# A two-layer hybrid decoder trunk: first mixer's join by 512 tokens with later squares, and a reordered end of the state-space scan

## The edit

At the join, norms of the second half are done by 512 tokens: `half_norm` does the post-norm and the next sums of one block, and `pre_h` of that block comes before the other block's `half_norm`. `about(0)` no longer squares each output as it is evicted; `about_sums` squares them on ScalarE after `abin_v(1)`, and post-norm and sums of `(1, 0)` and `(2, 0)` go by blocks too. Half of the normed products of one block (`share`) are scaled by VectorE in place of ScalarE. In the last of the four scan blocks, the outputs of the two halves `q` use two pairs of PSUM banks, each half is written to HBM by itself, and the loads of `load_g` are issued after the second write; the scan's states are copied in two pieces. The first output block of `wout(5, 0)` comes before the gated unit, and the sums of `(5, 0)` are added up by GpSimd in a part of the weight ring.

```diff
--- before.py
+++ after.py
@@ -567,7 +567,7 @@
         sq_n = [0]
 
         PRE_CHAIN = ()
-        POST_CHAIN = ((0, 0), (0, 1), (2, 0), (2, 1), (3, 0), (3, 1), (5, 1))
+        POST_CHAIN = ((5, 0), (0, 0), (0, 1), (2, 0), (2, 1), (3, 0), (3, 1), (5, 1))
 
         def stat_to(chain, i, acc, n=512):
             if chain and i == 0:
@@ -607,10 +607,13 @@
             act(r, PS(6 + nn), AF.Ln, bias=EPS)
             act(r, r, AF.Exp, scale=-0.5, cls=-2)
 
-        def pre_h(s, p, nn, yb=None):
+        def pre_h(s, p, nn, yb=None, share=False):
             r = RS.f(4096 + nn * 2048, [[1, 512]])
             for k in range(8):
                 tt(y_at(k, nn, yb=yb), x_at(k, p * HS + nn * 512), r, ALU.mult, cls=ncls[0])
+                if share and k % 2:
+                    ts(h_at(p, k, nn * 512), y_at(k, nn, yb=yb), gsc(s, k), modc(s, k), ALU.mult, ALU.add, cls=0)
+                    continue
                 act(h_at(p, k, nn * 512), y_at(k, nn, yb=yb), AF.Identity, bias=modc(s, k), scale=gsc(s, k), cls=ncls[0])
 
         def post_norm(s, p, perm=False, store=False, yb=None, blocks=((0, 512, 0), (512, 512, 1))):
@@ -634,10 +637,15 @@
                         dma("sp", d_out[k * 128:(k + 1) * 128, p * HS + t:p * HS + t + n], xv, ("out", p), 0, 512 * n,
                             writes=[("out", (k * 8 + p * 4 + t // 256) * GRAN, (k * 8 + p * 4 + (t + n) // 256) * GRAN)])
 
-        def evac(bank, j, nn, chain=False, yb=None, on_act=False):
+        def half_norm(s, p, s2, p2, nn, yb=None):
+            post_norm(s, p, yb=yb, blocks=((nn * 512, 512, nn),))
+            pre_stats(s2, p2, nn)
+            pre_rstd(nn)
+
+        def evac(bank, j, nn, chain=False, yb=None, on_act=False, sums=None):
             y = y_at(j, nn, yb=yb)
             act(y, PS(bank), AF.Copy, cls=0)
-            acc = RS.f(nn * 2048, [[1, 512]])
+            acc = (sums or RS).f((16384 if sums else 0) + nn * 2048, [[1, 512]])
             q = stat_to(chain, j, acc)
             if on_act:
                 act(q, PS(bank), AF.Square, cls=0)
@@ -677,10 +685,10 @@
                     tt(u_at(m, nn), PS(pb), u_at(m, nn), ALU.mult, cls=0)
                 mod_feed(feed)
 
-        def wout(s, p, feed, each=None, mid=None):
+        def wout(s, p, feed, each=None, mid=None, js=range(8), sums=None):
             l, sub, _ = ORDER[s]
             f = 0 if sub == 0 else 1
-            for j in range(8):
+            for j in js:
                 base = (j % 2) * 2
                 for half in range(2):
                     slot = ring_load(d_wout[l, f, j, :, half * 1408:(half + 1) * 1408], 1408)
@@ -691,7 +699,7 @@
                     if mid is not None and half == 0:
                         mid(j * 2, 2 - base)
                 for nn in range(2):
-                    evac(base + nn, j, nn, (s, p) in POST_CHAIN)
+                    evac(base + nn, j, nn, (s, p) in POST_CHAIN, sums=sums)
                 if each is not None:
                     each(j, [len(P.ops) - 2])
                 if mid is not None:
@@ -1053,8 +1061,19 @@
                 for nn in range(2):
                     for k in range(8):
                         mm(PS(base + nn), rb(a_slot[0], k * 256 + (j % 2) * 128), yc(p, k, nn * 512), start=(k == 0), stop=(k == 7))
-                    evac(base + nn, j, nn, yb=yb, on_act=True)
+                    if p:
+                        evac(base + nn, j, nn, yb=yb, on_act=True)
+                    else:
+                        act(y_at(j, nn, yb=yb), PS(base + nn), AF.Copy, cls=0)
                 mod_feed(feed)
+
+        def about_sums(yb):
+            for nn in range(2):
+                for j in range(8):
+                    sq_n[0] += 1
+                    q = SQ.b((sq_n[0] % 2) * 1024, [[1, 512]])
+                    act(q, y_at(j, nn, yb=yb), AF.Square)
+                    mm(PS(4 + nn), ones, q, start=(j == 0), stop=(j == 7), cls=-1)
 
         o_T, o_B, o_C, o_At = 0, 4096, 8192, 12288
         o_tmp, o_xb, o_u8 = 16384, 20480, 24576
@@ -1151,8 +1170,9 @@
                     d = 1 << lev
                     level(lev, 3 * d - 1, 2 * d - 1, (128 - d) // (2 * d))
                 cp(X.b(o_xb, [[256, 8], [128, 2]]), CST.f(o_carry + blk * 32, [[1, 8], [32, 2]]))
-                for im in range(2):
-                    act(X.b(o_xb + im * 256 + 2, [[256, 8], [1, 127]]), X.f(xo + im * 32, [[1, 8], [16, 127]]), AF.Copy)
+                for q in range(2):
+                    for im in range(2):
+                        act(X.b(o_xb + q * 2048 + im * 256 + 2, [[256, 4], [1, 127]]), X.f(xo + im * 32 + q * 16, [[1, 4], [16, 127]]), AF.Copy)
                 if p == 0:
                     cp(CST.f(o_carry + blk * 32, [[32, 2], [1, 8]]), X.f(xo + 127 * 64, [[8, 2], [1, 8]]))
 
@@ -1160,18 +1180,26 @@
                 dma("sp", HT.b(o_T, [[1, 2048]]), Td[:, blk * 2048:(blk + 1) * 2048], "tt", bat(), 524288, reads=[("Td", 0, 8 * GRAN)])
                 dma("sp", HT.b(o_C, [[1, 2048]]), Cd[:, blk * 2048:(blk + 1) * 2048], "tc", bat(), 524288, reads=[("Cd", blk * 2 * GRAN, (blk * 2 + 2) * GRAN)])
                 ys = (blk % 2) * 8192
+                top = blk == 3
+                late = 9000.0 if top and p == 0 else SLACK
                 for q in range(2):
                     for i in range(4):
                         for g2 in range(2):
                             gl = (q * 4 + i) * 2 + g2
-                            o = PS(7 - g2, i * 128, [[1, 128]])
+                            o = PS(7 - g2 - 2 * (top and q), i * 128, [[1, 128]])
                             p0 = g2 * 64
-                            mm(o, HT.b(o_T + gl * 256, [[1, 128]]), u8(blk, gl), start=True, stop=False, cls=-1)
+                            mm(o, HT.b(o_T + gl * 256, [[1, 128]]), u8(blk, gl), start=True, stop=False, cls=-1, slack=late)
                             for im in range(2):
                                 mm(o, HT.b(o_C + (gl // 2) * 512 + im * 256, [[1, 128]], p0, 64), X.b(o_xb + (gl // 2) * 512 + im * 256, [[1, 128]], p0, 64),
-                                   start=False, stop=(im == 1), cls=-1)
+                                   start=False, stop=(im == 1), cls=-1, slack=late)
                     for g2 in range(2):
-                        act(X.b(ys + (q * 8 + g2) * 256, [[256, 4], [1, 128]]), PS(7 - g2), AF.Gelu_apprx_tanh)
+                        act(X.b(ys + (q * 8 + g2) * 256, [[256, 4], [1, 128]]), PS(7 - g2 - 2 * (top and q)), AF.Gelu_apprx_tanh)
+                    if top:
+                        dma("sp", yv[:, blk * 2 + q, :], X.b(ys + q * 2048, [[1, 1024]]), ("yl", q), bat(), 262144,
+                            writes=[("Yd%d" % p, (blk * 2 + q) * GRAN, (blk * 2 + q + 1) * GRAN)])
+                        y_end[0] = len(P.ops) - 1
+                if top:
+                    return
                 dma("sp", yv[:, blk * 2:(blk + 1) * 2, :], X.b(ys, [[1024, 2], [1, 1024]]), ("yd", blk % 2), bat(), 524288,
                     writes=[("Yd%d" % p, blk * 2 * GRAN, (blk * 2 + 2) * GRAN)])
 
@@ -1184,11 +1212,14 @@
                 scan(blk)
                 yphase(blk)
 
+        y_end = [0]
+
         def load_g(p):
             gv = Yd[p].rearrange("(m j q) c -> m q j c", j=8, q=128)
             for k in range(8):
                 dma("sp", H[0].b(k * 2048, [[128, 8], [1, 128]]), gv[k], ("g", k), bat(), 262144,
                     reads=[("Yd%d" % p, k * GRAN, (k + 1) * GRAN)])
+                P.ops[-1]["order"].add(y_end[0])
 
         def glu(yb, each=None, chain=False):
             for j2 in range(8):
@@ -1243,20 +1274,26 @@
         wout(0, 1, 1.5, mid=mid)
         mixer0_copy()
         ncls[0] = 0
-        post_norm(0, 1)
-        pre_norm(1, 1)
+        mod_need(1, "a")
+        for nn in range(2):
+            half_norm(0, 1, 1, 1, nn)
+            pre_h(1, 1, nn)
         ncls[0] = 1
         reload(0, range(4))
         about(0, U, 1.0)
         reload(0, range(4, 8))
         abin_v(1, range(8))
-        post_norm(1, 0, yb=U)
+        about_sums(U)
+        mod_need(2, "a")
+        for nn in range(2):
+            half_norm(1, 0, 2, 0, nn, yb=U)
         abin_u(1, range(4))
         for g in range(4):
             for nn in range(2):
                 pool_mm(1, g, nn, Y.f(16384 + g * 4096 + nn * 2048, [[1, 512]]))
         H.reverse()
-        pre_norm(2, 0, yb=U)
+        pre_h(2, 0, 0, yb=U, share=True)
+        pre_h(2, 0, 1, yb=U)
         v_norm(1)
         for m in range(NM):
             win(2, 0, 1.0, m, m + 1)
@@ -1297,11 +1334,12 @@
         pre_norm(5, 0)
         s5(1)
         win(5, 0, 1.0)
+        wout(5, 0, 0.0, js=range(1), sums=RING)
         load_g(1)
         glu(X, chain=True)
         post_norm(4, 1, perm=True, yb=X)
         pre_norm(5, 1, yb=X)
-        wout(5, 0, 0.0, lambda j, a: reload(0, [j], a))
+        wout(5, 0, 0.0, lambda j, a: reload(0, [0, 1] if j == 1 else [j], a), js=range(1, 8), sums=RING)
         post_norm(5, 0, store=True)
```

## The program it belongs to

```python
def rmsnorm(x, g):
    return x * lax.rsqrt(jnp.mean(x * x, axis=-1, keepdims=True) + EPS) * g

def sublayer(x, fn, mod_k, g_pre, g_post, res_weight):
    shift, scale, gate = mod_k[:, 0, None, :], mod_k[:, 1, None, :], mod_k[:, 2, None, :]
    h = rmsnorm(x, g_pre) * (1.0 + scale) + shift
    y = rmsnorm(fn(h), g_post)
    return x + res_weight * gate * y

def swiglu(h, w_in, w_out):
    a, b = jnp.split(h @ w_in, 2, axis=-1)
    return (jax.nn.silu(a) * b) @ w_out

def reference(x, c, ...):             # x: (8, 2048, 1024) float32
    cond = jax.nn.silu(c)
    for l in range(2):
        mod = (cond @ ada_w[l] + ada_b[l]).reshape(-1, 3, 3, 1024)
        x = sublayer(x, swiglu of width 2816, mod[:, 0], ..., 0.5)
        if l == 0:   # z = h @ ab_w_in; pooling of z[:512] || gated unit of the rest; joined @ ab_w_out
            x = sublayer(x, pool_and_sgu_mixer, mod[:, 1], ..., 1.0)
        else:        # h @ ssm_w_in; complex diagonal scan over time; gelu; a * sigmoid(b) of g @ w_glu
            x = sublayer(x, s5_mixer, mod[:, 1], ..., 1.0)
        x = sublayer(x, swiglu of width 2816, mod[:, 2], ..., 0.5)
    return x
```

## The kernel as it stood

| | |
|---|---|
| time, median of 3 runs (lowest to highest) | 2448.69 us (2447.6 to 2456.56) |
| the profiled execution: its own time / span of its slowest core | 2441.95 / 2440.4 us |
| spans of the 8 cores | 2423.6 to 2440.4 us |
| TensorE (PE) busy | 2303.0 us, 94% |
| VectorE (DVE) / ScalarE (ACT) / GpSimd (POOL) busy | 53% / 41% / 13% |
| chain that ended last, by engine | PE 74%, DVE 12%, issue 5%, DMA 3%, SyncE's queue 3%, ACT 3% |

### One profiled run, no edit

The page is one execution under the profiler, slowest core; times in us unless marked ns, Lnnn a source line. Parts: engine busy times, 40 slices in busy tenths (PEclk is TensorE's granted clock), DMA queues, the critical chain, the costliest instruction groups (busy, mean ns, idle before and its releaser), DMA issues.

```text
span 2440.4 us, 34487 instructions; the slowest of 8 cores (2423.6 to 2440.4 us)
## 1 busy us (share of the span) xinstructions
PE 2303.0 (94%) x11147; PEld 1058.4 (43%) x11365; DVE 1286.1 (53%) x2367; ACT 1000.5 (41%) x1533; POOL 317.5 (13%) x456
## 2 busy tenths in 40 slices
PE   2899999999889999999999999999998998999997
PEld 0344444444334444444444444444443443444446
DVE  4499355247788462743281125387365882455215
ACT  3534344143784651621171126363376463352111
POOL 0000221012000003100400120002200000210111
PEclk9999999999999999999999999999999998999999
DMA  8776778655546666666754456745668555368532
GB/s 244 164 158 155 153 145 174 152 111 125 152 113 147 139 144 132 139 155 143 135 119 74 69 85 144 171 103 118 117 141 201 107 120 103 62 140 173 104 55 75
DMA packets 143617, 320.94 MB, mean 132 GB/s; under 512 B 54081, under 2 KB 56513, under 8 KB 143442
## 3 DMA queue, kind: packets, MB, share of 16 engines
q0 software_dynamic: 50400, 161.67, 41.1%
q1 hardware_dynamic: 93042, 157.06, 20.6%
HBM read 445.41 MB, written 36.49 MB: 197 GB/s over the span
## 4 chain that ended last, share of the span: by engine, by line
PE 74%; DVE 12%; issue 5%; DMA 3%; SPq 3%; ACT 3%; DVEq 0%; ACTq 0%; POOLq 0%; POOL 0%
PE ps L381 74%; DVE xT_sb L397 6%; SPq L425 3%; DVE HB L397 2%; DMA ring<-win_r 1%; DVE Ureg L397 1%; DVE Ureg L402 1%; DMA xT_sb<-xT 1%; DVE Yreg L402 1%; ACT HB L392 1%; DVE Yreg L397 1%; ACT L392 1%; DVE ring L503 1%; ACT rstd L392 1%; DVEq L244 0%
## 5 line engine op out<-in xcount | busy, mean ns | idle before, releaser
L381 PE MATMUL ps<-HB,ring 128*128 128x512 bf16 x3505 | 805.1, 382 | 24.9 <-DMA HB<-Yd_scr 8.2
L381 PE MATMUL ps<-HA,ring 128*128 128x512 bf16 x3000 | 684.7, 381 | 42.9 <-DMA ring<-win_r 27.1
L381 PE MATMUL ps<-Ureg,ring 128*128 128x512 bf16 x2415 | 544.2, 380 | 5.5 <-DMA ring<-wout_r 2.5
L381 PEld LDWEIGHTS ps<-HB,ring 128*128 128x128 bf16 x3584 | 348.1, 98 | 447.5 <-issue 42.3
L397 DVE TENSOR_TENSOR Ureg<-ps,Ureg 128x512 bf16<-128x512 f32 (+1 forms) x368 | 253.4, 689 | 504.6 <-PE ps L381 449.4
L392 ACT ACTIVATE Ureg<-ps 128x512 bf16<-128x512 f32 (+1 forms) x400 | 237.5, 595 | 596.0 <-PE ps L381 590.1
L381 PEld LDWEIGHTS ps<-HA,ring 128*128 128x128 bf16 x3072 | 298.3, 98 | 399.1 <-issue 50.8
L381 PEld LDWEIGHTS ps<-Ureg,ring 128*128 128x128 bf16 x2464 | 240.6, 98 | 292.6 <-issue 6.0
L392 ACT ACTIVATE Yreg<-ps 128x512 f32<-128x512 f32 (+2 forms) x184 | 105.6, 577 | 461.0 <-PE ps L381 436.5
L425 POOL DMA_DIRECT2D ring<-win_r x176 | 94.0, 534 | 1181.9 <-PE ps L381 1112.5
L397 DVE TENSOR_TENSOR sqt<-ps,Yreg 128x512 bf16<-128x512 f32 (+1 forms) x121 | 79.7, 659 | 310.1 <-ACT Yreg L392 307.7
(11 more groups left out here) (130 smaller groups left out, 1324.0 us busy)
## 6 DMA issues: line engine op xcount, KB each, us to landing
ring<-win_r POOLq DMA_DIRECT2D x176, 512.0 KB, 5.8
ring<-ada_r SPq DMA_DIRECT2D x128, 512.0 KB, 4.2
ring<-wout_r POOLq DMA_DIRECT2D x112, 352.0 KB, 5.2
Xs_scr<-xT_sb SPq DMA_DIRECT2D x24, 512.0 KB, 7.8
xT_sb<-Xs_scr SPq DMA_DIRECT2D x24, 512.0 KB, 5.9
xT_sb<-xT SPq DMA_DIRECT2D x32, 256.0 KB, 9.0
ring<-glu_r POOLq DMA_DIRECT2D x16, 512.0 KB, 5.7
outT<-xT_sb SPq DMA_DIRECT2D x24, 256.0 KB, 7.2
```

The costliest lines, as they stand in the source:

```text
L381: P.op("pe", lambda e: e.matmul(o.ap, l.ap, r.ap, start=start, stop=stop), reads=keys(l, r), writes=keys(o), cost=max(0.8 * l.n, r.n / 2.4 ...
```

## Expected

TensorE was taken to wait at the join and after the second scan for VectorE and ScalarE chains or transfers; 12 + 9 + 3 = 24 us saved, less 3 for new waits, gave about 2428 us, range 2415 to 2446 us.

## On the chip

Run time stayed within half a per cent, down by 0.33%.

The changed kernel takes 2444.84 us (median of 12 runs), the kernel before 2450.9 us beside it (12 runs); some executions of any kernel are slower on the cores of one die, and without these, as in every time and ratio from here on (and in the profiled execution with whole copies, below, of which only cores 4 to 7 are read), the changed kernel takes 2442.74 us (9 runs), a ratio of 0.9967, 95% interval 0.9951 to 0.9982. That is 8 us (4 to 12) saved, where about 21 us were forecast.

The account below looks back on a forecast made before the run.

Parts of the forecast that it names:

- The halves go out some 2 us sooner, and 9 of the 13 us of waiting go: Second scan's end: halves written sooner and one output block (9.6 us) filling the wait save 9 of 13 us.
- the order rule: Second scan's end: all eight loads now stand behind the writes, about 1 us of issue each.
- Only 3 us set aside for new waits: Whole kernel: 3 us taken off the gain for waits that come up elsewhere from the reordered program.
- 3 us from sums by GpSimd: Moved output block: its sums by GpSimd take 14 small matmuls off TensorE, 3 us.
- 12 of 20 us at the join: Join: norms of the first 512 tokens start while the others are still added, saving 12 of about 20 us lost.
- the late squares: Join: later squares delay the next sums; slower if they hold the second norm chain back by the first's gain.
- Nothing from the first scan: First scan: the prediction has no term for it; its sum holds only join, second scan's end and GpSimd sums.
- The strongest case against: Join and second scan's end: late squares cancel the gain, loads behind both writes cost 10 us net: 2460 us; slower 0.06.

## Afterwards

### Why the prediction was right in direction and two and a half times too large

The kernel got faster, by 8 us (4 to 12) of about 21 forecast. The main cause of the shortfall is the second scan's end: the stage from the second scan to the last feed-forward unit. It was to give 12 us (9 from the wait, 3 from fewer sums on TensorE), and it grew, from 310.2 to 313.7 us (311.5 and 312.2 in two other runs of the same code), some 15 us short; the join fell 9 us short, and the first scan gave 6 us that nobody forecast. Two things made the second scan's end longer, each shown by a run. The loads of the gated unit's inputs write the buffer that the feed-forward unit running before them still reads; given 16 KB of their own, and nothing else changed, the stage fell to 304.0 us. And the new halves of the state copies brought stalls into the scan; with the copies whole again it fell to 302.3 us (312.7 with the change on the same four cores), with both to 299.4 us and the kernel to 2425.01 us, a ratio of 0.9923. That this comes near the forecast (2428 us, a ratio of 0.9915) is in part luck: about 9 us of what that kernel saves are from the first scan, where nothing was forecast.

The steps of the prediction, one by one:

- *The halves go out some 2 us sooner, and 9 of the 13 us of waiting go.* The writes went out 11 us sooner (issued by 2033 us, not from 2044 on). The step that failed is the next one, that the loads follow the writes: they follow the last matmul that reads their buffer. Output matmuls of the scan had been put ahead, so 65 matmuls of the feed-forward unit, the last readers of that buffer, came after them, and the loads were issued from 2046 us on, 13 us after the writes. The first 217 matmuls of the gated unit, where the wait lies, took 55.5 us, 3.9 less than before (59.4; 46.9 without any wait). The prediction took the order rule, loads behind both writes, for the danger; with that rule kept and the buffer changed, the loads followed the writes at once. The loads also took long: a median of 10.0 us from issue to landing, against 4.8 us where they went out earlier. In the 22 us from 2046 us GpSimd's queue, with three weight loads, and SyncE's took 45.9% and 37.4% of the DMA engines; where the loads went out earlier, one weight load was issued in the 12 us that they took. No run isolates what that sharing costs. The Trainium skill, "DMA: Bandwidth & Descriptors", section "Issuing engines are not separate DMA queues", says that DMAs issued from different engines end up on the same 16 DMA engines and interleave; these shares agree.
- *Only 3 us set aside for new waits, none named in the scan.* Up to the gated unit's first matmul the stage takes 149.3 us without the moved block, 6.6 more than before. With the copies in halves the schedule, made at build time, puts the first matmuls on the states further ahead: in the second of the four blocks 215 feed-forward matmuls of the stage come before them, 243 with whole copies. The scan on VectorE ends no sooner for it (55.0 us into the stage, 54.3 with whole copies). So on 7 of the 8 cores TensorE stands for 2.1 us there, and for 1.65 to 2.1 in the last block; before, its stalls in the scan were 0.5 to 0.8 us. On these 7 cores the granted clock halves for 6.8 us behind the first stall, and on 4 of the 8 it halves (once more, on three of them) for 10 to 14 us, near the start of the last block's outputs. With whole copies the stall on one core shrank from 2.15 us to nothing, and the slow group of 12 matmuls from 5.22 to 2.75 us.
- *3 us from sums by GpSimd.* The prediction counted 14 small matmuls off TensorE; the trace has 12 fewer (11365 weight loads before, 11353 after), worth 2.6 us at 0.219 us each. But the last part of the stage lost 8.7 us, where the 9.5 us of the moved block and these 2.6 make 12.1: about 3.4 us came back as waits, the longest of 1.89 us for ScalarE's norm work (timeline of core 2 of the changed kernel, below). The term came to nothing; no run isolates it.

```profile
2153.42 0.38 PE L381 MATMUL ps<-rstd,consts 128*128 128x512 bf16 x1 [1.89 <-ACT rstd L392]
...
2160.28 0.38 PE L381 MATMUL ps<-rstd,consts 128*128 128x512 bf16 x1 [0.66 <-ACT rstd L392]
```

- *12 of 20 us at the join.* It gave 3.1, the second large miss. The first half of the mechanism was right: on core 2 the second half's `h` came 9 to 11 us sooner against the start of the stage, and TensorE's first stretch there lost its waits. The size failed at the next norms. VectorE was through with the first norms at 665.2 us, but started the next chain at 682.2. Its sums were ready at 678.0, from squares that ScalarE had just done, and VectorE's queue still held the last of 32 statistics of the gating values; against the start of the stage the chain starts 4.2 us sooner than before. From 674.4 to 708 us VectorE is busy 29.9 of 33.6 us, and 17.2 of the next 21. With the scalings that the change hands to VectorE left on ScalarE the stage takes 175.7 us, 1.7 less, not far outside the spread of runs with an equal join (176.5 to 178.3). The prediction suspected the late squares; a run with early ones made the stage 5.0 us longer, because ScalarE then holds up the projection. What else would bring the 12 us was not tried.
- *Nothing from the first scan.* It gave 6.2 us here and about 8 in the runs that repeat it. Before, TensorE stood 4.9 to 5.3 us in front of the last block's first state matmul on every core (row below, core 2 before), and the clock halved for 6.8 us from within that wait on; in the trace after neither is there. The change gives these matmuls a longer slack in the schedule (`late`) and also splits the block's banks and writes; copies in halves are not the reason, since with whole copies the gain stayed (265.0 and 266.9 us). The diff showed `late`, and the prediction read past it. No run isolates it.

```profile
1702.28 0.29 PE L381 MATMUL ps<-xT_sb,HB 64*128 64x128 bf16 x2 [5.31 <-ACT xT_sb L392]
```

The strongest case against, late squares and loads behind both writes costing 10 us net, had the right places and, in each, a different mechanism from the one that acted.

### What to carry to other kernels

Before you price an earlier transfer, list everything that it waits for: its source, its turn in the queue, and the last reader of the buffer that it overwrites; the last one here was worth 9.7 us of 2445. A finer split can let a fixed schedule place a consumer sooner than its producer really ends: here stalls of under 1 us became ones of 2 us with a slower clock behind them, 10.4 us in all. Work that is put ahead on one engine pushes back what stood there, so follow the displaced work to the buffer that it frees.

### What was not expected of the hardware

Falls of TensorE's granted clock followed stalls of 1 to 2 us, but not each of them. With the change, on cores 0, 1 and 3 to 7 a stretch of 6.8 us at 1.2 GHz follows the first stall of about 2.1 us in the second scan, while before, with stalls of 0.5 to 0.8 us there, none of the 8 cores has one. It is no fixed rule: core 2 had a stall of 2.09 us, in front of other matmuls of the scan, without a fall, and then fell for 10.2 us behind one of 1.21 us among short matmuls; with the inputs in their own buffer, core 4 kept full clock through two stalls of 2.09 and 2.08 us. In the first scan a stall of 1.1 us had a fall of 6.8 us behind it on cores 0, 3 and 4 of the changed kernel, and at the same place on no core of the kernel with that buffer. Nor is a stall needed: with whole copies and the own buffer together, the clock fell for 3.4 or 6.8 us on 7 of 8 cores near the end of 42 short matmuls in a row, with no stall over 0.25 us ahead of it in that block of the scan.
